# Making the shared keys and values inside the last mixer, with per-token head norms and a causal mask added by matmul

## The diff under test

The six `w_kv_2` chunks move from ahead of the third feed-forward layer into the last mixer. The rows for them are still normed and turned ahead of that layer (into the second activation buffer, which the layer leaves alone), beside its first pair of chunks. In the mixer three query chunks and three key chunks alternate, then come the chunk of memory queries and the first chunk of values; the other two chunks of values are multiplied in steps 2 and 5 of the attention. The head norm is another one: TensorE sums the squares of each token and head into 8 columns (`token_sums`), VectorE and ScalarE make the 8 factors, VectorE widens them to 512 columns, TensorE turns them back (`token_scales`), and VectorE multiplies after the rotation. All matmuls of zeros inside this stage are gone, while those at its two ends stay. The causal mask is added in PSUM by two matmuls of 16-bit data (`ident_b`, `mask_b`), VectorE takes the maxima straight from PSUM, and ScalarE takes its exponentials from there too.

```diff
@@ -128,11 +128,13 @@
     rows("w_o_2", 0, (3, 0, 1, 2))
     starts["ffn1"] = len(plan)
     ffn("ffn2_w_gate_2", "ffn2_w_up_2", "ffn2_w_down_2", 0)
-    cols("w_kv_2", None, 6)
     starts["ffn2"] = len(plan)
     ffn("ffn1_w_gate_2", "ffn1_w_up_2", "ffn1_w_down_2", 1)
+    for i in range(3):
+        cols("b_w_in_2", 0, 1, CW * i)
+        cols("w_kv_2", None, 1, CW * i)
     cols("b_w_in_2", 0, 1, CW * 3)
-    cols("b_w_in_2", 0, 3)
+    cols("w_kv_2", None, 3, CW * 3)
...
+        ident_b, mask_b = sb("ident_b", [P, P], BF16), sb("mask_b", [P, P], BF16)
...
+        qk_sq, qk_turned, qk_scale = [area(1024, 512), area(1536, 512)], area(2048, 2, TOK), area(2560, 512)
...
-        act_evac = set(range(0, 4)) | set(range(22, 26)) | set(range(kv_at + 3, kv_at + 6))
+        last_mix = starts["ffn2"] + 3 * PAIRS
...
-        MIXED_TURN = 2
+        MIXED_TURN, KV_TURN = 2, 9
         def fill_bank(fill):
+            if fill // 4 == KV_TURN:
+                return ps[fill % 4]
...
-                ahead = min(fills, 4 if first // 4 in WIDE_TURNS else 2)
-                if first:
-                    pe.wait_ge(xlo_ready, first)
+                ahead = min(fills, 4 if first // 4 in WIDE_TURNS + (KV_TURN,) else 2)
+                if first // 4 != KV_TURN:
+                    n["fresh"] = first + fills - KT // 2
+                    if first:
+                        pe.wait_ge(xlo_ready, first)
...
-            def causal_scores(q, k):
-                scores([(slice(0, 128), [(q[:, 0:P], k[:, 0:P])]), (slice(128, 384), [(q[:, P:TOK], k[:, 0:TOK])])])
+            def causal_scores(q, k, masked=False):
+                parts = [(slice(0, 128), [(q[:, 0:P], k[:, 0:P])]), (slice(128, 384), [(q[:, P:TOK], k[:, 0:TOK])])]
+                if masked:
+                    parts = [(slice(0, 128), [(q[:, 0:P], k[:, 0:P]), (ident_b[:, :], mask_b[:, :])]),
+                             (slice(128, 256), [(q[:, P:TOK], k[:, 0:P])]),
+                             (slice(256, 384), [(q[:, P:TOK], k[:, P:TOK]), (ident_b[:, :], mask_b[:, :])])]
+                scores(parts)
...
-            def swiglu(q, x, before_last=None):
+            def swiglu(q, x, before_last=None, late_clear=False):
                 s, b = ffn_starts[q], FT * q
-                for bank in range(4):
-                    pe.matmul(ps[bank][:, :], zeros[:, 0:P], zeros[:, :], start=True, stop=False, skip_group_check=True)
+                def clear():
+                    for bank in range(4):
+                        pe.matmul(ps[bank][:, :], zeros[:, 0:P], zeros[:, :], start=True, stop=False, skip_group_check=True)
...
+                    if first:
+                        pe.wait_ge(xlo_ready, first)
                 for i in range(ahead):
...
+                if late_clear:
+                    pair(0, s % SPLIT, False, True)
+                else:
+                    clear()
+                with pe.Fori(int(late_clear), PAIRS - 1) as i:
                     pair(i, s % SPLIT, False)
...
             keep_busy(16, ps[7])
             turn(xn, (xn_ready, 18))
-            c0 = ffn_starts[1] + 3 * PAIRS
-            linear_cols(c0, 1, True)
             turn(xn, (xn_ready, 18))
-            linear_cols(c0 + 1, 1)
-            x_ready()
-            hs = n["hs"]
-            head_sums()
-            linear_cols(c0 + 2, 1)
-            rotate(kb_t[:, 0:2, :], hs + 1)
-            head_sums()
-            linear_rows(c0 + 3, 1)
-            rotate(kb_t[:, 2:4, :], hs + 2)
-            head_sums()
-            linear_rows(c0 + 4, 1)
-            rotate(kb_t[:, 4:6, :], hs + 3)
-            linear_rows(c0 + 5, 1)
-            pe.wait_ge(evac_a, evac_count[c0 + 5][1])
-            pe.wait_ge(rope_done, 3)
-            swiglu(2, 0)
+            swiglu(2, 0, late_clear=True)
             keep_busy(16, ps[7])
             turn(xn, (xn_ready, 20))
             c0 = ffn_starts[2] + 3 * PAIRS
-            linear_cols(c0, 1, True)
-            linear_cols(c0 + 1, 1)
             hs = n["hs"]
-            x_ready()
-            head_sums()
-            linear_cols(c0 + 2, 1)
-            head_sums()
-            linear_cols(c0 + 3, 1)
-            spare = linear_bank(c0)
-            rotate(qb_t[:, 0:2, :], hs + 2)
-            pe.wait_ge(evac_v, evac_count[c0][1])
-            keep_busy(8, spare)
-            head_sums()
-            keep_busy(14, spare)
+            def token_sums(i):
+                pe.wait_ge(sq_ready, hs + i + 1)
+                for tt in range(TT):
+                    for j in range(2):
+                        mm = pe.matmul(ps[6][:, 4 * tt + 2 * j:4 * tt + 2 * j + 2],
+                                       qk_sq[i % 2][:, j * TOK + tt * P:j * TOK + tt * P + P], blk64[:, 0:65:64],
+                                       start=True, stop=True, skip_group_check=True)
+                mm.then_inc(hs_done, 1)
+            def rotated(i):
+                pe.wait_ge(evac_a, evac_count[c0 + i][1])
+                heads = (qb_t, kb_t)[i % 2][:, i // 2 * 2:i // 2 * 2 + 2, :]
+                pe.matmul(ps[4][:, :], rot, heads.rearrange("p a b -> p (a b)"), start=True, stop=True).then_inc(rot_done, 1)
+            def token_scales(i):
+                pe.wait_ge(hr_ready, i + 1)
+                if i >= 1:
+                    pe.wait_ge(rope_done, i)
+                for j in range(2):
+                    for tt in range(TT):
+                        mm = pe.transpose(ps[7][:, j * TOK + tt * P:j * TOK + tt * P + P],
+                                          qk_scale[:, (2 * tt + j) * P:(2 * tt + j) * P + P], ident)
+                mm.then_inc(hb_done, 1)
+            for i in range(7):
+                if i == 1:
+                    x_ready()
+                linear_cols(c0 + i, i % 2, i == 0)
+                if i >= 2:
+                    token_scales(i - 2)
+                if i >= 1:
+                    token_sums(i - 1)
+                    rotated(i - 1)
+            linear_rows(c0 + 7, 1)
+            token_scales(5)
+            token_sums(6)
             def beside_heads(step):
                 if step == 0:
-                    rotate(qb_t[:, 2:4, :], hs + 3)
-                    keep_busy(8, spare)
-                    head_sums()
-                    keep_busy(16, spare)
-                if step == 1:
-                    rotate(qb_t[:, 4:6, :], hs + 4)
-                    keep_busy(8, spare)
+                    token_scales(6)
+                    pe.wait_ge(hms_ready, hs + 7)
                 if step == 2:
+                    linear_rows(c0 + 8, 1)
+                    pe.wait_ge(hn_ready, hs + 1)
+                    pe.wait_ge(evac_a, evac_count[c0 + 7][1])
+                if step == 3:
                     pe.wait_ge(rope_done, 6)
-                if 2 <= step < 16:
-                    keep_busy(2, spare)
-            pe.wait_ge(rope_done, 4)
+                if step == 5:
+                    linear_rows(c0 + 9, 1)
+            pe.wait_ge(rope_done, 5)
             attend([causal_head(head) for head in range(12)] + [memory_head(1, head) for head in range(4)], beside_heads)
             pe.wait_ge(o_evac, n["out"])
-            start_outer(c0 + 4)
+            start_outer(c0 + 10)
             for i in range(4):
-                linear_outer(c0 + 4, i, i, 0)
+                linear_outer(c0 + 10, i, i, 0)
             keep_busy(14, ps[5])
...
             c0 = ffn_starts[2] + 3 * PAIRS
-            for i in range(3):
-                round_to(c0 + i + 4)
-                head_squares(c0 + i)
-                head_root()
-            round_to(c0 + 7)
+            hs = n["hs"]
+            def query_or_key(i, dst, gain):
+                used(c0 + i)
+                if i >= 2:
+                    act.wait_ge(hs_done, hs + i - 1)
+                act.activation(qk_sq[i % 2], linear_bank(c0 + i)[:, :], ACT.Square).then_inc(sq_ready, 1)
+                act.activation(dst, bank_rows(c0 + i), ACT.Copy,
+                               scale=cols[:, G_HEAD + gain:G_HEAD + gain + 1]).then_inc(evac_a, 1)
+            def token_root():
+                act.wait_ge(hms_ready, n["hs"] + 1)
+                act.activation(krt[:, 0:8], kms[:, 0:8], ACT.Sqrt).then_inc(hrt_ready, 1)
+                n["hs"] += 1
+            def values(i):
+                used(c0 + 7 + i)
+                act.activation(vb_a[:, :, i * CW:i * CW + CW], bank_rows(c0 + 7 + i), ACT.Copy).then_inc(evac_a, 1)
+            for i in range(7):
+                round_to(c0 + i + 3)
+                if i < 6:
+                    query_or_key(i, (qb_t, kb_t)[i % 2][:, i // 2 * 2:i // 2 * 2 + 2, :], (HG_Q, HG_K)[i % 2])
+                else:
+                    query_or_key(i, qm_t[1], HG_MQ + 1)
+                if i >= 1:
+                    token_root()
+            round_to(c0 + 10)
+            values(0)
+            token_root()
             def beside_heads(step):
-                if step == 0:
-                    head_squares(c0 + 3)
```

(176 more changed lines are left out.)

7 lines of the change are left out of this document (removed).

## The program it belongs to

```python
def rms_norm_2(x, g):
    y = x * lax.rsqrt(jnp.mean(x * x, axis=-1, keepdims=True) + EPS)
    return y * g

# layer 1: shared keys and values, 12 heads of 64, from h as it is here
k, v = jnp.split(rms_norm_2(h, kv_norm_g) @ w_kv, 2, axis=-1)
k = partial_rope(rms_norm_2(k.reshape(B, S, 12, 64), k_norm_g), positions)

h = h + 0.5 * swiglu(rms_norm_2(h, ffn1_norm_g[1]), ...)        # third feed-forward layer
u = rms_norm_2(h, mix_norm_g[1]) @ b_w_in[0]                     # the last mixer
q = partial_rope(rms_norm_2(u[..., :768].reshape(B, S, 12, 64), b_q_norm_g[0]), positions)
q_mem = rms_norm_2(u[..., 768:].reshape(B, S, 4, 64), mem_q_norm_g[1])
primary = causal_attention(q, k, v)      # scores * 64 ** -0.5, mask, softmax, times v
mem_out = memory_attention(q_mem, ...)   # 4 more heads over 256 memory tokens
h = h + concatenate([primary, mem_out], -1) @ w_o[1]
h = h + 0.5 * swiglu(rms_norm_2(h, ffn2_norm_g[1]), ...)        # last feed-forward layer
```

## The kernel as it stood

| | before |
|---|---|
| time, median of 3 (range) | 1833.65 us (1831.34 to 1838.87) |
| the profiled execution: its own time / its span | 1838.21 us / 1836.2 us |
| granted TensorE clock, mean of the span | 0.979 |
| busy: TensorE / VectorE / ScalarE | 1683.2 / 962.0 / 693.6 us |
| chain that ended last | PE 68%, DMA 19%, DVE 8%, ACT 3% |

### One profiled run, no edit

How to read it: one execution, slowest core, us unless ns; L and a number is a source line. 1 busy time by engine, 2 the same in 40 slices (tenths; PEclk the granted TensorE clock), 3 DMA queues, 4 the chain that set the end, 5 groups by cost and what they waited for, 6 DMA issues and landing times.

```text
span 1836.2 us, 30802 instructions
## 1 busy us (share of the span) xinstructions
PE 1683.2 (92%) x12728; PEld 1340.8 (73%) x12745; DVE 962.0 (52%) x1561; ACT 693.6 (38%) x1024; POOL 49.3 (3%) x53
## 2 busy tenths in 40 slices
PE   6998989887887878899999899999899998999998
PEld 6987866554545655788888678887788876568887
DVE  4786451111111111666678666666866667746665
ACT  5444441011100101444452264445444454445443
POOL 2000000000000000200002200000000000000000
PEclk9999999999999999999999999999999999899999
DMA  9644369999999999555543045654445643025560
GB/s 303 202 142 149 115 235 423 429 428 429 429 428 429 428 428 394 188 188 170 190 161 115 1 133 188 206 185 136 146 158 200 204 162 115 24 69 172 194 206 23
DMA packets 167979, 409.50 MB, mean 223 GB/s; under 512 B 5351, under 2 KB 137598, under 8 KB 155628
## 3 DMA queue, kind: packets, MB, share of 16 engines
q1 hardware_dynamic: 166048, 404.54, 59.0%
q0 software_dynamic: 1632, 4.01, 0.8%
q10 hardware_dynamic: 236, 0.06, 0.0%
HBM read 407.54 MB, written 1.05 MB: 223 GB/s over the span
## 4 chain that ended last, share of the span: by engine, by line
PE 68%; DMA 19%; DVE 8%; ACT 3%; issue 1%; SPq 0%; ACTq 0%; DVEq 0%
PE bank L1066 18%; DMA odd_expert<-in_w_up_dram 15%; PE bank L1068 9%; PE bank L552 9%; PE bank L554 9%; PE bank L553 9%; DMA odd_expert<-in_w_gate_dram 4%; PE bank L880 3%; PE bank L1050 2%; DVE wlo L1665 2%; PE bank L668 2%; PE bank L694 1%; DVE prob L1928 1%; PE bank L905 1%; ACT whi L1240 1%; PE bank L564 1%
## 5 line engine op out<-in xcount | busy, mean ns | idle before, releaser
L1066 PE MATMUL bank<-x,whi 128*128 128x512 f32 x1408 | 501.3, 400 | 5.3 <-DVE wlo L1665 4.1
L1068 PE MATMUL bank<-x,wlo 128*128 128x256 f32 x1408 | 395.8, 281 | 0.0
L1066 PEld LDWEIGHTS bank<-x,whi 128*128 128x128 f32 x1408 | 265.2, 188 | 73.6 <-DVE wlo L1665 4.4
L2174 DVE TENSOR_TENSOR wlo<-raw,whi 128x2048 fp32r<-128x2048 f32 x120 | 273.9, 2311 | 34.3 <-ACT whi L1542 28.7
L1068 PEld LDWEIGHTS bank<-x,wlo 128*128 128x128 f32 x1408 | 266.6, 189 | 1.5
L1542 ACT ACTIVATE whi<-raw 128x2048 fp32r<-128x2048 f32 x120 | 225.3, 1912 | 60.3 <-PE bank L554 60.3
L1665 DVE TENSOR_TENSOR wlo<-raw,whi 128x2048 fp32r<-128x2048 f32 x67 | 152.7, 2288 | 67.2 <-ACT whi L1240 66.6
L1240 ACT ACTIVATE whi<-raw 128x2048 fp32r<-128x2048 f32 x67 | 127.1, 1909 | 50.9 <-PE bank L554 43.8
L552 PE MATMUL bank<-whi,hh_hi 128*128 128x512 f32 x352 | 138.4, 393 | 0.0
L554 PE MATMUL bank<-wlo,hh_hi 128*128 128x512 f32 x352 | 137.7, 391 | 0.0
L553 PE MATMUL bank<-whi,hh_lo 128*128 128x512 f32 x352 | 137.2, 390 | 0.0
(11 more groups left out here) (305 smaller groups left out, 2354.8 us busy)
## 6 DMA issues: line engine op xcount, KB each, us to landing
raw<-in_ffn_w_gate_dram SPq DMA_DIRECT2D x44, 1024.0 KB, 5.3
raw<-in_ffn_w_up_dram SPq DMA_DIRECT2D x44, 1024.0 KB, 6.4
raw<-in_ffn_w_down_dram SPq DMA_DIRECT2D x44, 1024.0 KB, 5.9
raw<-in_w_gate_dram SPq DMA_DIRECT2D x16, 2048.0 KB, 21.4
raw<-in_w_up_dram SPq DMA_DIRECT2D x16, 2048.0 KB, 24.7
raw<-in_w_down_dram SPq DMA_DIRECT2D x16, 2048.0 KB, 24.9
odd_expert<-in_w_gate_dram SPq DMA_DIRECT2D x16, 2048.0 KB, 26.3
odd_expert<-in_w_up_dram SPq DMA_DIRECT2D x16, 2048.0 KB, 26.4
```

Of the source, the lines that this page charges most:

```text
L1066: pe.matmul(bank[:, :], hi[:, k, :], x_both[x][:, k, :, :].rearrange("p b n -> p (b n)"), start=k == 0, stop=False, skip_group_check=True)
L1068: mm = pe.matmul(bank[:, 0:TOK], lo[:, k, :], xhi[x][:, k, :], start=False, stop=k == KT - 1, skip_group_check=True)
L2174: dve.tensor_tensor(wlo[:, c0_ % SPLIT, :], raw[:, c0_ % RAW, :], whi[:, c0_ % SPLIT, :].bitcast(F32), ALU.subtract).then_inc(lo_ready, 1)
```

## Expected

TensorE was taken to bound both places. Mixer up to attention step 2 plus 18 us, remaining attention plus 2, first stage minus 47.5 give -27.5 us; predicted 1807 us, range 1796 to 1823.

## Measured

Change in run time: -0.36%.

The changed kernel took 1828.14 us (median of 16 runs, 1826.65 to 1830.35), the kernel before 1835.16 us (median of 16, 1831.24 to 1838.87). The ratio is 0.9964, with an interval of [0.9955, 0.9972]: faster by 0.36%, 7 us, where 27 us were forecast, and outside the range of 1796 to 1823 us. The profiled execution took 1827.93 us. Two executions in the later runs were far longer than the others of their kernel (1919.91 and 3358.51 us); they count in the medians given there, but not in the ratios.

The account below looks back on a forecast made before the run.

Parts of the forecast that it names:

- The stage ahead of the third feed-forward layer: Ahead of that layer: six chunks of keys and values go nearly whole, so 47.5 us are taken off.
- second transposition: At the start of the third feed-forward layer: one more transposition of the first stage, adding about 1 us.
- Seven column chunks at 8 us: Last mixer: 6.4 us each plus an estimated 1.6 us for sums over tokens, rotation and turning back, 56 us.
- the short reciprocal: Head norms of the last mixer: it replaces one of 3.35 us over 512 columns, so VectorE keeps pace.
- 75 us in place of 57 us: Last mixer up to attention step 2: chunks 56 us, first values and last norm 8, attention with second chunk 11; plus 18.
- The rest of the attention: Remaining attention, 40 us before: third chunk 6 us, stall 2 us, 6 us lost again; plus 2 us.
- 6 us back: Remaining attention: saving from no zero matmuls, the mask in PSUM and early steps at full clock, 6 us.
- The clock: Remaining attention: early steps run at full clock after the dense chunks, counted within a joint saving of 6 us.
- the strongest way to lose: Attention without zero matmuls falls to the lower clock: 1.6 us more a step, 20 us; slower by over 0.5%: 0.04.
- The stall: Remaining attention: a stall behind weight splits, 2 us.
- The mask: Remaining attention: the mask in PSUM, counted within a joint saving of 6 us.

## Review

### Why the prediction was wrong

**The main cause.** The change was expected to win 27 us and won 7 us, in the main because TensorE ran at half clock, 1.2 GHz, for 37 us of the last mixer's attention. It fell there behind a wait of 3.5 us, in which TensorE had nothing to do because ScalarE rounded two weight chunks (3.71 us) ahead of the copy that TensorE needed. With zero matmuls in this wait, in one of 1.7 us ahead of it and in one of 1.5 us that shows once the others are filled, and nothing else changed, the granted clock was 1.00 throughout and the kernel took 1814.07 us in place of 1828.14 us: 14 us, or two thirds of the 21 us that were missing to the forecast of 1807 us. (Each set beside the kernel before of its own runs, ratios 0.9878 and 0.9964, it is nearer 16 us.) Most of the rest is the waits themselves, which take their time filled or not: some 7 us with the third, where 2 us were priced. (The terms of the forecast add up to 27.5 us, which is 1806 us from the 1833.65 us measured before it; it states 1807.)

**The stage ahead of the third feed-forward layer.** The six chunks of keys and values that stood there were forecast to save 47.5 us, net of a second transposition. The traces show 48.6 us: the end of that layer came 49.7 us earlier, 1.1 us of which were there before the stage began. This step was right, and the cost of the second transposition (3.7 us for both in place of 2.0 us for one) was about what was allowed for, 1 to 2 us.

**Seven column chunks at 8 us.** The seven chunks of queries and keys were forecast at 8 us each, 56 us in all, and took 51.0 us. The first two, which have no head work behind them yet, took 5.9 us each; from the fourth on a period is 7.94 us. TensorE's timeline of the changed kernel shows the extra work between two chunks, the turning back of the factors, the sums over tokens and the rotation, and then the next period:

```profile
1494.86 0.60 PE L1221 MATMUL bank<-cst,arena 128*128 128x128 f32 x4
1495.29 0.95 PE L1203 MATMUL bank<-cst,arena 128*128 128x2 f32 x8
1496.11 1.10 PE L1212 MATMUL bank<-arena,cst 128*128 128x512 f32 x2
...
1502.80 0.60 PE L1221 MATMUL bank<-cst,arena 128*128 128x128 f32 x4
```

From 1494.86 to 1502.80 us is one period, with no idle time. The reading that the short reciprocal lets VectorE keep pace was right as well: TensorE waited for none of it. From the first of these chunks to step 2 of the attention the mixer was forecast to take 75 us in place of 57 us and took 71.1 us in place of 54.7 us. So it grew by 16.3 us, near the 18 us forecast, but in part by luck, as both terms were too long: the 75 us by 3.9, mostly in the chunks, and the 57 us by 2.3, since its last window ran into the next step.

**The rest of the attention.** This is the step that failed. It was forecast to grow by 2 us: 6 us for the third chunk of values, 2 us of stall, and 6 us back. It grew by 23.0 us. With all waits filled the same stretch grew by 7.7 us (51.7 in place of 44.0 us). Three terms of it were off:

- The clock. The prediction let the steps run at full clock because dense chunks stand ahead of them, and counted on it for part of the 6 us back. The dense chunks did give full clock at their end, but what counted was the wait behind them. The loss is 14 us, by the run with all waits filled. The prediction had named low clock as the strongest way to lose (a step 1.6 us longer, 20 us in all; it was 1.9 us, 4.4 in place of 2.5 us), but it left it out of the likeliest case and gave the missing zero matmuls as its cause. The runs showed another split: steps without zero matmuls kept the full clock where no wait broke them up, the falls came with waits, and zero matmuls behind a fall shorten the time at half clock. With two in each of steps 8 to 15 and the waits left in, the clock was back after 10 us and the kernel took 1819.7 us; the kernel before, with two in each step, also lost it for 10 us, behind a wait of 2.39 us.
- The stall. It was priced at 2 us behind weight splits on VectorE, and was 5.2 us, in two pieces behind ScalarE's rounding; a third of 1.5 us, which is behind VectorE's splits, shows once these two are filled. ScalarE's own order was not followed in the prediction: it works its `beside` part before the copy of the same step. Turning that order round only moved the wait: one of 5.4 us, behind VectorE's splits, stood in the place of two, and the time was 1826.41 us.
- The mask. It was counted with what the steps would save. Put alone into the kernel before, it made that kernel 0.26% slower (ratio 1.0026 [1.0009, 1.0043]), as TensorE sets the pace of the steps: 2.93 us in place of 2.51 us for a causal step. In the changed kernel at full clock it eats up just what leaving out the zero matmuls gives: its steps take 2.5 us, as before.

The Trainium skill says on its page "TensorE: Matmul & The Clock Gate", in the section "What's actually happening", that the slow clock is the default state and that activity releases it. The traces agree in part: the stretch at half clock ended after 10 us with zero matmuls in the steps, but without them it lasted 37 us although the trace has TensorE busy for 36.5 us of 37.0. Its section "HAM oscillation — how this bites in real kernels" tells of a kernel in which waits for data bring the slow clock back again and again. Here the clock was at half 0.6 us behind the wait of 3.5 us, and already inside the wait of 5.4 us.

What stays open: at which waits the clock falls. It fell behind waits of 1.49, 1.69 and 2.39 us, each time 0.6 to 1.9 us after TensorE had work again; it did not fall behind one of 1.51 us in the kernel before, where eight zero matmuls follow, nor behind the 1.28 us ahead of the mixer's first chunk. No run varied the length of a wait alone. Also not run was the changed kernel with the mask back on VectorE and the waits filled; by 0.42 us in 12 steps it might take about 1809 us, which is an estimate from the two runs above, and only if the clock holds.

### What to carry to other kernels

When independent work (here: two weight chunks to be rounded) is put into a step of a pipeline, look at each engine's order inside the step and ask which wait of TensorE it opens. A wait of a few microseconds is not priced by its length: here waits of 5.2 us cost some 14 us more by the clock behind them. Zero matmuls belong first of all into the waits; in steps that hold the full clock anyway they cost time (1815.36 us with two in each, 1814.07 us without). Work moved from VectorE onto TensorE is no gain in a step that TensorE paces.

### What the runs showed of the hardware

The same attention steps, without any zero matmuls, held the full clock once they had it (2.5 us a step, clock 1.00 from 1563 us to the end of the attention, with all waits filled) and did not get it back for 37 us once they had lost it, although the trace then calls TensorE busy for 36.5 of 37.0 us. So in these steps the busy share of a trace does not tell which of the two levels they run at; the level at which the stretch was entered does. What brought the full clock back sooner was other work: two zero matmuls in each step, after 10 us (in the changed kernel and in the kernel before alike), and a chunk of dense matmuls, after 3.4 us.
